# The even mixer of a hybrid decoder in two phases: all input products first, then one whole out-projection

### What is the reference?

```python
def even_mixer(h, hist_pool, hist_conv, start_pos, w_in, pool_w, pool_scale, conv_w, conv_b, ln_g, ln_b, w_out):
    z = jnp.einsum('btd,de->bte', h, w_in)                       # 1024 -> 5 x 1024
    a_in, a_gate, b_val, b_glu, b_gate = jnp.split(z, ...)
    a = multiscale_pool_minus_self(concat([hist_pool, a_in]), start_pos)     # windows 2, 4, 8, 16
    a = jnp.einsum('btgc,gce->btge', a, pool_w).reshape(Bn, T, W_A) * pool_scale
    a = a * jax.nn.silu(a_gate)
    v = b_val * jax.nn.sigmoid(b_glu)
    c = causal_dwconv(concat([hist_conv, v]), conv_w) + conv_b               # width 31
    c = jax.nn.silu(layernorm(c, ln_g, ln_b)) * jax.nn.silu(b_gate)
    y = jnp.einsum('bte,ed->btd', jnp.concatenate([a, c], axis=-1), w_out)   # 2048 -> 1024
```

### Which lines change?

All input tiles come first, with "bgate" j behind channel tile j up to j = 5. ScalarE instead of VectorE reads the pooled product out of PSUM, and y of the pooled branch (channel tiles 0 to 5) and all eight gates go to DRAM scratch. Then the out-projection runs as one piece of 64 tiles, in the order of `Y_ORDER`, with the two sums of the layer norm among its tiles; y is made from raw tiles reloaded by DMA, in two buffers in turn (the buffer pair (c.Yh, c.Yl) follows itself once). Some semaphores are merged.

```diff
+Y_ORDER = [("outa", 3), ("outa", 0), ("outa", 1), ("outa", 2)] + [("outb", g) for g in range(4)]
 def even_plan():
-    for g in range(4):
-        order += [(n, 2 * g) for n in ("glu", "val", "ain", "agate")]
-        if g:
-            order += [("outa", g - 1, k) for k in range(KD)]
-        order += [(n, 2 * g + 1) for n in ("glu", "val", "ain", "agate")]
-        order += [("pool", 2 * g), ("pool", 2 * g + 1)]
-    order += [("bgate", 0), ("bgate", 1)]
-    order += [("sum", 0), ("sum", 1)]
-    order += [("outa", 3, k) for k in range(KD)]
-    for g in range(4):
-        if g < 3:
-            order += [("bgate", 2 * g + 2), ("bgate", 2 * g + 3)]
-        order += [("outb", g, k) for k in range(KD)]
+    for j in range(KD):
+        order += [(n, j) for n in ("glu", "val", "ain", "agate")]
+        if j < KD - 2:
+            order += [("bgate", j)]
+        if j % 2:
+            order += [("pool", j - 1), ("pool", j)]
+    order += [("bgate", KD - 2), ("bgate", KD - 1)]
+    for kind, g in Y_ORDER:
+        for k in range(KD):
+            order += [(kind, g, k)]
+            if (kind, g) == ("outa", 0) and k in (1, 2):
+                order += [("sum", k - 1)]
...
+    PAIRS_OF_Y = ((Mh, Ml), (c.Yh, c.Yl), (Mh, Ml), (c.Yh, c.Yl), (Mh, Ml), (c.Yh, c.Yl), (c.Yh, c.Yl), (c.Y2h, c.Y2l))
+    RAW_OF_Y = (PZ, GS, GS, GS, SS, GS, SS, GS)
...
     # SyncE: between the weight loads
+        def load_ya(g):
+            if g:
+                sp.wait_ge(y_lo, 2 * g + 2)
+            else:
+                sp.wait_ge(ya_made, KD)
+            sp.wait_ge(ya_stored, 32 * (g + 1))
+            sp.dma_start(GS[:, :, :], y_scratch[2 * g:2 * g + 2].rearrange("j p n -> p j n")).then_inc(ya_in, 16)
...
     # ScalarE
+        def pooled_product(j):
+            if j >= 2:
+                act.wait_ge(ya_stored, 16 * (j - 1))
+            evacuate(("pool", j), PZ[:, j % 2, :], ACT.Copy, scale=c.prm[:, j, ROW_POOL:ROW_POOL + 1])
+        def store_ya(j):
+            act.wait_ge(ya_made, j + 1)
+            if j:
+                act.wait_ge(ya_stored, 16 * j)
+            act.dma_start(y_scratch[j], PZ[:, j % 2, :]).then_inc(ya_stored, 16)
...
             pool_tail(j)
+            if j % 2 == 0 and j:
+                store_ya(j - 2)
             pooled_high(j)
+            if j % 2 == 0 and j:
+                store_ya(j - 1)
...
             evacuate(("agate", j), GS[:, j % 2, :], ACT.Silu)
+            if j < KD - 2:
+                branch_gate(j)
+                store_gate(j)
+            if j % 2:
+                pooled_product(j - 1)
+                pooled_product(j)
...
     # VectorE
+        for j in range(KD):
+            value(j)
+            conv(j, 0, 3)
+            if j:
+                add_stats(j - 1)
+            conv(j, 3, 8)
+            if j % 2 == 0 and j:
+                ya(j - 2)
+                ya(j - 1)
+            conv(j, 8, 12)
+            pooling(j)
+            conv(j, 12, 16)
+            pooled_low(j)
+            at = 16
+            if j == KD - 1:
+                conv(j, 16, 28)
+                ya(j - 1)
+                conv(j, 28, 30)
+                ya(j)
+                conv(j, 30, 38)
+                y_low(0, 0)
+                conv(j, 38, 42)
+                y_low(0, 1)
+                at = 42
+            conv(j, at, STEPS)
+            conv_samples(j)
...
+        adds(0, 0, 1)
+        add_stats(KD - 1)
+        adds(0, 2, 3, 4, 5)
+        y_low(1, 0)
+        adds(0, 6)
+        y_low(1, 1)
+        adds(0, 7)
+        adds(1, 0, 1, 2, 3)
+        variance()
...
+                adds(5, 6, 7)
+        y_low(6, 0)
+        y_low(6, 1)
+        normalise(6)
+        normalise(7)
+        memory.reciprocals(dve)
+        memory.low(dve, 0, 0)
+        adds(6, 0, 1, 2)
```

More of the change, by code:

```diff
@@ L478, in stage_load @@
     ST = lay(c, "x_rstd", [P, T // P + 1])
-    prm_in, gain_in, ident_zero, ident_made, const_made = sem("prm_in"), sem("gain_in"), sem("ident_zero"), sem("ident_made"), sem("const_made")
+    prm_in, gain_in, ident_made, const_made = sem("prm_in"), sem("gain_in"), sem("ident_made"), sem("const_made")
     tiles = T // P + 1
     x_in = [sem(f"x_in{i}") for i in range(tiles)]
-    prm_turned, prm_copied = sem("prm_turned"), sem("prm_copied")
+    prm_copied = sem("prm_copied")
     x_turned, h_turned = sem("x_turned"), sem("h_turned")
@@ L521, in gpsimd @@
     def gpsimd(pool):
-        nc.gpsimd.memset(c.ident[:, :], 0.0).then_inc(ident_zero, 1)
-        pool.wait_ge(ident_zero, 1)
+        nc.gpsimd.memset(c.ident[:, :], 0.0).then_inc(ident_made, 1)
+        pool.wait_ge(ident_made, 1)
         nc.gpsimd.affine_select(out=c.ident[:, 0:P], in_=c.ident[:, 0:P], compare_op=ALU.not_equal, fill=1.0,
@@ L561, in turn_prm @@
                                       c.ident[0:ROWS, 0:ROWS])
-                mm.then_inc(prm_turned, 1)
-        pe.wait_ge(ident_made, 1)
+                mm.then_inc(x_turned, 1)
+        pe.wait_ge(ident_made, 2)
         for t in range(tiles):
@@ L630, in vector @@
         for h in range(2):
-            dve.wait_ge(prm_turned, h + 1)
+            dve.wait_ge(x_turned, 2 * tiles + h + 1)
             v.tensor_copy(c.prm[:, 4 * h:4 * h + 4, :],
@@ L693, in stage_even @@
     CB = lay(c, "e_C", [P, 2, TP])
-    S1 = lay(c, "e_S1", [P, TP])
-    S2 = lay(c, "e_S2", [P, TP])
+    SS = lay(c, "e_SS", [P, 2, TP])
+    S1, S2 = SS[:, 0, :], SS[:, 1, :]
     Mh = lay(c, "e_Mh", [P, 2, TP], F32R)
@@ L708, in stage_even @@
     HS = SG[:, 1076:1076 + ODD]
+    end_of_layout = c.at
+    c.at = c.y_hi_at
+    PZ = lay(c, "e_PZ", [P, 2, TP])
+    c.at = c.y_lo_at
+    GB = lay(c, "e_GB", [P, 2, TP])
+    c.at = end_of_layout
+    PAIRS_OF_Y = ((Mh, Ml), (c.Yh, c.Yl), (Mh, Ml), (c.Yh, c.Yl), (Mh, Ml), (c.Yh, c.Yl), (c.Yh, c.Yl), (c.Y2h, c.Y2l))
+    RAW_OF_Y = (PZ, GS, GS, GS, SS, GS, SS, GS)
+    y_scratch = nc.dram_tensor("ya_scratch", (KD, P, TP), F32, kind="Internal").ap()
+    g_scratch = nc.dram_tensor("gate_scratch", (KD, P, TP), F32, kind="Internal").ap()
+    ya_made, ya_in, gate_in = sem("e_ya_made"), sem("e_ya_in"), sem("e_gate_in")
+    ya_stored, gate_stored = sem("e_ya_stored"), sem("e_gate_stored")
     hist_in, hist_turned, hist_copied = sem("e_hist_in"), sem("e_hist_turned"), sem("e_hist_copied")
@@ L712, in stage_even @@
     first_taps = sem("e_first_taps")
-    cv, stats, squared, stored = sem("e_cv"), sem("e_stats"), sem("e_squared"), [sem("e_c_stored0"), sem("e_c_stored1")]
+    cv, stats, squared, stored = sem("e_cv"), sem("e_stats"), sem("e_squared"), sem("e_c_stored")
     level, m_done, m_hi, m_lo, y_hi, y_lo = sem("e_level"), sem("e_m_done"), sem("e_m_hi"), sem("e_m_lo"), sem("e_y_hi"), sem("e_y_lo")
@@ L730, in sync, with load_conv, load_gates @@
     def sync(sp):
+        def load_ya(g):
[5 more added lines that the diff above has]
+            sp.dma_start(GS[:, :, :], y_scratch[2 * g:2 * g + 2].rearrange("j p n -> p j n")).then_inc(ya_in, 16)
+        def load_conv(n):
+            if n < 2:
+                sp.wait_ge(stored, 16 * KD)
+                sp.wait_ge(stats, 3 * (7 + n))
+            else:
+                sp.wait_ge(yb, n - 1)
+            sp.dma_start(CB[:, n % 2, :], scratch[n]).then_inc(c_in[n % 2], 16)
+        def load_gates(g):
+            if g == 0:
+                sp.wait_ge(ln_sum, 2)
+            else:
+                sp.wait_ge(y_lo, 2 * g + 6)
+            sp.wait_ge(gate_stored, 32 * (g + 1))
+            sp.dma_start(RAW_OF_Y[4 + g][:, :, :], g_scratch[2 * g:2 * g + 2].rearrange("j p n -> p j n")).then_inc(gate_in, 16)
         u = 0
@@ L751, in sync @@
             elif kind in ("outa", "outb") and tile[2] == 0:
-                for src in out_units(w_out, (WB if kind == "outb" else 0) + 256 * j):
+                for q, src in enumerate(out_units(w_out, (WB if kind == "outb" else 0) + 256 * j)):
                     G.load(sp, u, u, src)
                     u += 1
-            if tile == ("outb", 1, 0):
+                    if q == 1 and kind == "outa" and j < 3:
+                        load_ya(j)
+            if tile == ("outa", 1, 0):
+                load_conv(0)
+                load_conv(1)
+                load_gates(0)
+            if kind == "outb" and tile[2] == 0 and j < 3:
+                load_conv(2 * j + 2)
+                load_conv(2 * j + 3)
+                load_gates(j + 1)
+            if tile == ("outb", 2, 0):
                 sp.wait_ge(rows_stored, 80 * KD)
                 sp.wait_ge(hist_turned, KD)
-                sp.wait_ge(ln_sum, 2)
+                wait_result(sp, ("outb", 0, KD - 1))
                 memory.load(sp)
[L760 to L767, removed]
     def gpsimd(pool):
@@ L815, in tensor @@
                         tails(j - 1)
-                if tile == ("bgate", 0):
+                if tile == ("bgate", KD - 2):
                     tails(KD - 1)
@@ L826, in tensor @@
                 k = j % 2 if kind == "pool" else tile[2]
[L827 to L830, removed]
```

(274 more changed lines are left out.)

10 lines of the change are left out of this document (1 added, 9 removed).

### Where does the old version spend its time?

How to read it: one execution, slowest core, us unless ns; L and a number is a source line. 1 busy time by engine, 2 the same in 40 slices (tenths; PEclk the granted TensorE clock), 3 DMA queues, 4 the chain that set the end, 5 groups by cost and what they waited for, 6 DMA issues and landing times.

```text
span 2596.7 us, 40702 instructions
## 1 busy us (share of the span) xinstructions
PE 2394.8 (92%) x15756; PEld 2296.8 (88%) x15756; DVE 1553.1 (60%) x1842; ACT 714.0 (27%) x1302; POOL 1040.9 (40%) x707
## 2 busy tenths in 40 slices
PE   6999989897998899998799999999999999799997
PEld 6989989897997788897799999999999999698887
DVE  5899999997546232225776767676766555223223
ACT  4222223222224312104422222222222123302214
POOL 4322322221223424544556565655653225153453
PEclk8999999998998899999799999999999999899999
DMA  3111211111121313313022121212123211322331
GB/s 108 47 52 56 60 53 54 57 49 58 59 92 33 106 46 122 121 54 104 17 59 67 58 66 57 66 57 65 57 64 136 96 63 37 114 86 73 121 121 73
DMA packets 228660, 187.20 MB, mean 72 GB/s; under 512 B 11146, under 2 KB 219538, under 8 KB 228546
## 3 DMA queue, kind: packets, MB, share of 16 engines
q1 hardware_dynamic: 218560, 174.94, 21.5%
q10 hardware_dynamic: 9986, 10.68, 1.2%
HBM read 161.73 MB, written 23.84 MB: 71 GB/s over the span
## 4 chain that ended last, share of the span: by engine, by line
issue 37%; PE 36%; POOL 17%; DVE 6%; ACT 2%; DMA 1%; POOLq 0%; SPq 0%; DVEq 0%; ACTq 0%
PE PS L267 20%; POOL w_lo L197 8%; PE PS L1929 6%; POOL w_lo L190 5%; PE PS L1386 2%; PE PS L1471 2%; PE PS L1432 2%; POOL norm_ACC L343 1%; POOL odd_B L1904 1%; POOL w_raw L1911 1%; PE PS L1440 1%; ACT a_E L1612 1%; PE PS L1411 1%; PE PS L2481 0%; DVE a_st L1674 0%
## 5 line engine op out<-in xcount | busy, mean ns | idle before, releaser
L190 POOL TENSOR_TENSOR w_lo<-w_raw,w_hi 128x512 fp32r<-128x512 f32 x276 | 396.3, 1442 | 829.6 <-ACT w_hi L184 822.1
L267 PE MATMUL PS<-h_hi,w_hi 128*128 128x364 f32 x1344 | 301.7, 333 | 21.9 <-POOL w_lo L190 10.4
L267 PE MATMUL PS<-h_hi,w_lo 128*128 128x364 f32 x1344 | 299.9, 332 | 0.0
L267 PE MATMUL PS<-h_lo,w_hi 128*128 128x364 f32 x1344 | 298.6, 330 | 0.0
L215 POOL TENSOR_TENSOR w_hi<-w_raw,ones 128x512 fp32r<-128x512 f32 x96 | 123.6, 1288 | 343.0 <-PE PS L267 244.8
L197 POOL TENSOR_TENSOR w_lo<-odd_B,w_hi 128x512 fp32r<-128x512 f32 x128 | 183.3, 1432 | 190.5 <-ACT w_hi L2037 190.4
L267 PE MATMUL PS<-y_hi,w_hi 128*128 128x364 f32 x960 | 218.7, 337 | 42.4 <-ACT e_GS L854 12.1
L267 PEld LDWEIGHTS PS<-h_hi,w_hi 128*128 128x128 f32 x1344 | 234.2, 190 | 25.8 <-issue 19.2
L267 PEld LDWEIGHTS PS<-h_hi,w_lo 128*128 128x128 f32 x1344 | 236.1, 190 | 0.0
L267 PEld LDWEIGHTS PS<-h_lo,w_hi 128*128 128x128 f32 x1344 | 235.1, 189 | 0.0
L267 PE MATMUL PS<-y_lo,w_hi 128*128 128x364 f32 x960 | 218.1, 336 | 0.0
(11 more groups left out here) (318 smaller groups left out, 5254.8 us busy)
## 6 DMA issues: line engine op xcount, KB each, us to landing
odd_B<-in_w_in_odd SPq DMA_DIRECT2D x96, 256.0 KB, 3.0
w_raw<-in_w_in_even SPq DMA_DIRECT2D x80, 256.0 KB, 2.9
a_KV<-in_cache_mem_k SPq DMA_DIRECT2D x64, 256.0 KB, 4.8
a_KV<-in_cache_mem_v SPq DMA_DIRECT2D x64, 256.0 KB, 4.5
y_scratch<-odd_CV SPq DMA_DIRECT2D x16, 544.0 KB, 2.7
odd_YR<-y_scratch SPq DMA_DIRECT2D x8, 1088.0 KB, 5.4
w_raw<-in_w_out_even SPq DMA_DIRECT2D x32, 256.0 KB, 2.7
w_raw<-in_w_q SPq DMA_DIRECT2D x32, 256.0 KB, 2.8
```

Of the source, the lines that this page charges most:

```text
L190: c.nc.gpsimd.tensor_tensor(c.Wl[:, slot % SPLIT, :], c.Wraw[:, slot % RAW, :], c.Wh[:, slot % SPLIT, :].bitcast(F32), ALU.subtract).then_ ...
L267: mm = pe.matmul(ps[:, q, 0:PART], w, a[:, q * PART:(q + 1) * PART], start=first and n == 0, stop=last and n == 2)
```

### How fast was the old version?

| | before |
|---|---|
| median of three runs | 2592.2 us |
| profiled execution, its span from first to last instruction | 2596.7 us |
| lowest and highest of the three runs | 2589.17 and 2597.68 us |
| TensorE busy | 2394.8 us (92%) |
| VectorE busy | 1553.1 us (60%) |
| ScalarE busy | 714.0 us (27%) |
| GpSimd busy | 1040.9 us (40%) |
| mean granted TensorE clock | 0.967 |

### What did the forecast say?

The prediction took TensorE to bound the even mixer, with VectorE as full in 130 to 585 us, so only TensorE's idle time could be won: 2592 - 20 - 2 = 2570 us, range 2548 to 2594.

### What happened to the run time?

Run time went down by 1.5%.

The kernel after takes 2555.27 us (median of four runs, 2552.29 to 2557.07) against 2591.18 us before (four runs, 2589.17 to 2597.68): a ratio of 0.9846 with the interval 0.9833 to 0.986, 35.9 us less.

A forecast was written before the change was run, and what follows sets the result against it.

The forecast's parts named there:

- Only TensorE's idle time can be won, since its products stay: Even mixer, about 65 to 780 us: TensorE does most work; idle 32.5 us to 585 us, 15.1 to 650, 3.8 afterwards.
- A channel tile with out-projection tiles leaves VectorE waiting, 34.0 us before its additions, and the next one leaves TensorE waiting: Mixer: VectorE and TensorE out of step; TensorE waits 12.1 us for the gate evacuation, 8.5 us for the pooled low part.
- VectorE's load in 130 to 585 us falls from 431 to about 392 us: Input-product stretch: 31 us of residual additions and 8 us of low parts leave VectorE; TensorE's load stays, pace becomes even.
- 20 of the 32.5 us idle in 130 to 585 us would be won: Input-product stretch: the evened pace of TensorE and VectorE wins 20 us of TensorE's 32.5 us idle time.
- The border between the two phases would cost about as much as before, because the last two channel tiles have no gate tile: At the border TensorE waits for the convolution about as long as the 15.1 us lost before, so little is won.
- Behind 650 us only 3.8 us are idle: Out-projection: two y buffers keep it going; one switch costs some 4 us, about what is idle there already.
- The stores and reloads of gates and y run beside a DMA share of 0.18: Mixer: 14 stores and 7 reloads run beside a DMA share of 0.18.
- Strongest way to slower: ScalarE's queue delays VectorE by 5 us in each channel tile: Store waits and reordered evacuations in ScalarE's queue cost 40 us over eight channel tiles, giving 2612 us; slower had chance 0.13.
- the 2: Second term subtracted in the forecast sum, 2 us beside the 20 us; the prediction doesn't say where it is won.

### Why was the prediction right in direction and too small?

The main cause: in the phase of the input products TensorE and VectorE were both near full and waited for each other in turn. The change takes work off VectorE there, and gives TensorE a gate tile, which asks little of VectorE, behind each of the first six channel tiles, in place of 24 out-projection tiles that each ask for an addition. TensorE's idle time in this phase fell from 29.5 to 5.5 us. The four rows go from the first to the last value product (VectorE's instruction that opens a channel tile): before; after; after with the six gate tiles moved behind the last channel tile; and after with VectorE work put back in the place of the additions (the last two are single runs). Columns: stretch, length, busy time of TensorE, its weight loads, VectorE, ScalarE and GpSimd (instructions), TensorE's clock as a share of full speed, DMA share, GB/s.

```profile
72.90:545.75 472.85, 443.38 (x2617) 439.15 (x2615) 445.15 (x529) 127.09 (x207) 121.32 (x73) 0.98 0.18 55
71.52:521.17 449.65, 444.12 (x2687) 443.33 (x2684) 418.91 (x498) 131.28 (x210) 135.52 (x73) 1.00 0.23 72
72.15:498.68 426.53, 384.34 (x2255) 381.81 (x2252) 410.87 (x499) 118.49 (x192) 121.06 (x61) 0.95 0.20 60
71.32:552.18 480.86, 451.74 (x2687) 450.12 (x2684) 448.35 (x522) 131.14 (x210) 139.10 (x73) 0.97 0.22 67
```

Both halves were needed. Without gate tiles in the phase TensorE idles 42.2 us of it and has their products still to do behind it: the kernel took 2596.8 us, no better than before. With the gate tiles spread but 32.0 us of VectorE work put back, VectorE's load is near that of before (448.4 against 445.2 us), TensorE idles 29.1 us, as much as before, and the kernel took 2582.6 us. No run gave the relieved VectorE the same six gate tiles in an uneven order within the phase; that they have to stand one behind each channel tile is argued from the pace below and not shown.

Before, a channel tile with eight out-projection tiles took 72 to 76 us, one without them 59 to 67 us. The starts of the value products of channel tiles 4 to 7 before, and of 4 to 7 after (start, duration, in brackets VectorE's idle time before):

```profile
330.25 1.30 DVE L1010 TENSOR_TENSOR e_V<-PS,e_SG 128x1092 f32<-128x1092 f32 x1
403.35 1.30 DVE L1010 TENSOR_TENSOR e_V<-PS,e_SG 128x1092 f32<-128x1092 f32 x1 [2.61 <-PE PS L267]
470.26 1.30 DVE L1010 TENSOR_TENSOR e_V<-PS,e_SG 128x1092 f32<-128x1092 f32 x1
545.75 1.30 DVE L1010 TENSOR_TENSOR e_V<-PS,e_SG 128x1092 f32<-128x1092 f32 x1 [3.22 <-PE PS L267]
```

```profile
328.58 1.30 DVE L1117 TENSOR_TENSOR e_V<-PS,e_SG 128x1092 f32<-128x1092 f32 x1 [3.22 <-PE PS L267]
393.33 1.29 DVE L1117 TENSOR_TENSOR e_V<-PS,e_SG 128x1092 f32<-128x1092 f32 x1
456.43 1.30 DVE L1117 TENSOR_TENSOR e_V<-PS,e_SG 128x1092 f32<-128x1092 f32 x1
521.17 1.30 DVE L1117 TENSOR_TENSOR e_V<-PS,e_SG 128x1092 f32<-128x1092 f32 x1
```

Before, the distances go 73, 67 and 75 us, with VectorE waiting ahead of every second one; after, they are 63 to 65 us.

Point by point:

- *Only TensorE's idle time can be won, since its products stay.* This step failed. Idle time of TensorE in the mixer fell by 31.2 us (67.3 to 36.1), and the same products took 11.4 us less busy time (705.7 to 694.2), which the sum had no term for. The mean granted clock over the mixer rose from 0.97 to 0.98, and it was 1.00 in the whole piece from 130 to 457 us, in which TensorE did not wait once.
- *A channel tile with out-projection tiles leaves VectorE waiting, 34.0 us before its additions, and the next one leaves TensorE waiting.* The two did wait in turn, but the rows were misread. Up to 615 us VectorE waited only 2.9 us before its additions and 8.4 us before the value products behind the first; the rest of the 34.0 us lies in the out-projection at the end. And the 12.1 us for which TensorE waited for the gate evacuation stood among the out-projection tiles, in the channel tiles that hold them (2.45, 4.04 and 5.57 us).
- *VectorE's load in 130 to 585 us falls from 431 to about 392 us.* This step failed too: it was 427.3 us, as the phase ended earlier and later work moved into the stretch. From the first to the last value product the load fell by 26.2 us and not by 39. The 39 us of additions and low parts did leave, but the steps that stayed took 12.6 us longer, 7 of them in one place: two steps at the middle of each convolution took 19.7 us in all over seven channel tiles, before 12.7 us. After, each took about 1.67 us in channel tiles 0 to 4, where a weight split of GpSimd runs beside them, and 0.75 us in tiles 5 to 7.
- *20 of the 32.5 us idle in 130 to 585 us would be won.* This term was too small: up to the last "agate" tile, which TensorE reaches at 516 us, all of it was won: TensorE does not wait once between 130 and 516 us.
- *The border between the two phases would cost about as much as before, because the last two channel tiles have no gate tile.* Right, with 18.0 us (10.65 and 7.34) against 11.3 us for the sums and 3.5 us for the last pooled low part. With the gate tiles two channel tiles later these waits were gone and the kernel took 2545.0 us.
- *Behind 650 us only 3.8 us are idle.* That held only to 780 us, where my stretch ended; the mixer ran on to 846 us, with another 14.6 us idle in 780 to 846 us, 8.2 us of it in one wait for the low part of the last y pair. After, that pair lies ready, and the out-projection as a whole waits 12.8 us instead of 18.8 us (the waits above a quarter of a microsecond, added up). With one y buffer the kernel took 2572.2 us.
- *The stores and reloads of gates and y run beside a DMA share of 0.18.* Right: the share rose to 0.23 in 130 to 585 us and 0.41 in 585 to 650 us, and no wait of TensorE is for them.
- *Strongest way to slower: ScalarE's queue delays VectorE by 5 us in each channel tile.* It did not happen; VectorE's largest wait for ScalarE in the convolution phase is 4.3 us in all, before the pooling, against 3.2 us. ScalarE's queue showed elsewhere: at the border the weights of the last "agate" tile came 5 us after its PSUM group was free (527.6 against 522.5 us), since their high parts stand behind the store of the convolution.

Put together, from the waits: 32.5 us won in the channel tiles, 6.7 us lost at the border (18.0 against 11.3), 6.0 us won in the out-projection, 11.4 us of busy time: 43.2 us, beside the 42.6 us that the mixer became shorter between the two traces. The forecast of 2570 us had 22 us in all (20 and 2, and no row gives the 2), the medians differ by 35.9 us. How the 8 us by which the traces lie further apart than the medians divide over these terms stays open.

### What carries over to other kernels?

Where two engines are both near full and wait for each other in turn, compare their work per step, not only over the stretch. Here the gain needed both the filler work on the one engine and the relief of the other: neither alone brought TensorE's idle time in the phase clearly below the 29.5 us of before. A period in a trace is the need of whichever engine paced it, so an engine's own need is read where it starts without idle time before it. Follow a stage to its last instruction before adding up what can be won in it, and count the slower products behind a wait along with the wait.

### What did the runs show of the hardware?

Products run slowly for a while behind a long wait. After, TensorE had been idle for 10.65 us before these groups of three matmuls (start, duration):

```profile
527.63 1.25 PE L267 MATMUL PS<-h_hi,w_hi 128*128 128x364 f32 x3 [10.65 <-POOL w_lo L190]
528.68 1.11 PE L267 MATMUL PS<-h_lo,w_hi 128*128 128x364 f32 x3
529.58 1.11 PE L267 MATMUL PS<-h_hi,w_lo 128*128 128x364 f32 x3
530.50 0.81 PE L267 MATMUL PS<-h_hi,w_hi 128*128 128x364 f32 x3
531.15 0.66 PE L267 MATMUL PS<-h_lo,w_hi 128*128 128x364 f32 x3
531.65 0.66 PE L267 MATMUL PS<-h_hi,w_lo 128*128 128x364 f32 x3
```

They start about 0.91 us apart and then 0.50 us: the granted clock is 0.50 from 528.68 to 530.50 us, the lower of the two levels (1.2 GHz), and 1.00 from 531.15 to 540 us, the upper (2.4 GHz). The mean clock of 457 to 585 us, where the two long waits lie, is 0.92. The Trainium skill, "TensorE: Matmul & The Clock Gate", section "What's actually happening", says that the slow state is the default and that activity releases it; this trace agrees, with 0.50 behind the wait of 10.65 us and 1.00 over the 327 us without a wait.

VectorE's need per channel tile depends on GpSimd. After, around two weight splits of GpSimd (the second fence), the same convolution steps took 0.74 us or 1.78 us:

```profile
469.36 0.74 DVE L1156 SCALAR_TENSOR_TENSOR e_C<-e_V,prm,e_C 128x513 f32<-128x513 f32 x1
470.02 1.78 DVE L1154 SCALAR_TENSOR_TENSOR e_C<-e_SG,e_C 128x512 f32<-128x512 f32 x1
471.72 1.77 DVE L1156 SCALAR_TENSOR_TENSOR e_C<-e_V,prm,e_C 128x513 f32<-128x513 f32 x1
473.42 0.74 DVE L1154 SCALAR_TENSOR_TENSOR e_C<-e_SG,e_C 128x512 f32<-128x512 f32 x1
```

```profile
469.93 3.02 POOL L190 TENSOR_TENSOR w_lo<-w_raw,w_hi 128x512 fp32r<-128x512 f32 x2 [5.45 <-ACT w_hi L184]
```

The Trainium skill, "SBUF — State Buffer", section "SBUF: two separate sides", says that a VectorE instruction with two SBUF inputs and a GpSimd instruction that reads SBUF exclude each other for a whole instruction; the 1 us that each of the two steps beside a split took longer agrees with it. A gate tile more in a channel tile brings two more such splits (73 GpSimd instructions in the phase of the input products with six gate tiles, 61 without), which VectorE's load per tile has to hold.
